# Output projection of a streaming encoder step: the left weights' split moved into the 48-row stage, the last 48 rows in plain fp32

## The chip, the cores and the metric

The kernel runs on one core of a Trainium2 chip. The metric is device time in microseconds of one execution; a profiled execution also gives its span, from its first to its last instruction.

## What is computed

One layer of a hybrid encoder over a prompt (16 learned rows and 1024 tokens) and 32 new rows of a second stream. Two attention groups share an input projection; their outputs, concatenated, go through ONE output projection with a residual, then a mixture of experts (32, two per token) and a final norm. The change touches the output projection and what lies around it:

```python
mix = token_mixers(sb_q, df_q, keys, q_pos, q_chunk, k_pos, k_chunk, lam, subln_g, lam_init)
h = h + jnp.einsum('btc,cd->btd', mix, w_out)
h = h + hier_moe(rms_norm(h, norm_ffn_g), w_group, b_group, w_router, b_router, w_gate, w_up, w_down)
```

`w_out` is 1024 x 1024, all of it float32. The 1072 rows make eight tiles of 128 and a last one of 48 (32 new rows, 16 prompt rows).

## The kernel before, in words

`build` runs the stages one after the other, each a block that all engines enter together: `project` (input projection), `attend` (attention of the eight full tiles), `stacked` (attention of the last 48 rows), `mix_out` (output projection, norm, router logits), `route`, `experts`, `combine`. Within a block each engine runs its own list of instructions in the order of the code, and semaphores tie the lists together; there is no planner.

**The 48-row stage, `stacked`.** Six jobs: two for the 16 prompt rows (jobs 0 and 1, the only ones here that read the prompt keys `kT_sb` and `kT_df`), four for the 32 new rows over the 2048 cached keys. A job makes scores on PE, weights on ACT and DVE, then `weigh`: PE transposes the weights by groups of four key tiles, ACT or DVE copies each group to SBUF (`keep_w`), PE multiplies it with the values. The left 512 columns of `w_out` are loaded in the middle of this stage (L1221), into the place of dead queries.

**The output projection, `mix_out`.** A product with an fp32 matrix is made of three reduced matmuls: x and w are each split into a high part (a copy to the fp32r type by ACT) and a low part (the difference, by DVE), and hi·hi, hi·lo, lo·hi add up in PSUM. So a tile of 128 rows and 512 output columns takes 8 chunks x 3 matmuls. `split_w(i)` splits a half of one column half of the weights: i = 0, 1 the left, 2, 3 the right, whose two pieces are loaded at the start of this stage (L1628). `sub(t)` is a small norm of each head of the second group, tile t: squares on ACT, a power on POOL, the product on DVE. Then PE transposes those four chunks (`transpose(("m", t))`), ACT and DVE take them to SBUF as hi and lo (`keep_T`); the first group's four chunks lie transposed in `mixT_sb` already. `outputs(t, n)` are the matmuls of column half n.

PE's list opens with `outputs(0, 0, 0)` (tile 0, left half, the four chunks that need no transpose), `transpose(("m", 0))`, `outputs(0, 0, 1)`, `outputs(0, 1, 0)`, `transpose(("m", 1))`, `outputs(0, 1, 1)`. Then comes for t = 1 to 9: transpose of tile t + 1, left half of tile t, transposes of the normed tile t - 1 (`"x"`), right half of tile t, router logits of tile t - 1. DVE's list in turn t: `keep_T` of both, `sub(t + 2)`, `residual(t)` (L1796, adds the input rows), `normalise(t)`, `keep_logits(t - 1)`; in turn 7 it also takes `decide`, the choice of experts for the first seven tiles:

```python
            if t < NT:
                residual(t)
                normalise(t)
            if t >= 1:
                keep_logits(t - 1)
            if t == DECIDED:
                dve.wait_ge(r_kept, DECIDED)
                then(decide(nc.vector, then, g, pr, 0, DECIDED))
```

So `keep_T(("x", 7))` and `residual(8)`, which come in turn 8, stand behind `decide` on DVE.

Of the kernel before, what the change touches and what calls it, by code (L numbers as in the profile page):

```python
# [22 lines left out]
P = 128  # L23
# [5 lines left out]
ALU = mybir.AluOpType  # L29
# [32 lines left out]
RING = 5  # L62
DECIDED = 7
EARLY = 2
NOWHERE = float(1 << 20)
# [50 lines left out]
def build(nc, A):  # L116

    with ExitStack() as keep:
# [18 lines left out]
        with ExitStack() as att:  # L137
            for n in ("sb", "df"):
                g["kT_" + n] = sb(att, "kT_" + n, [P, HP, NPR])
# [6 lines left out]
            g["mixT_sb"] = g["qT_sb"]  # L146
            with ExitStack() as qs:
# [958 lines left out]
def stacked(nc, A, g, st, sb, sem):  # L1106
# [277 lines left out]
    def _(act):  # L1384
# [28 lines left out]
        def keep_o(j):  # L1413
# [17 lines left out]
            last.then_inc(o_kept, 1)  # L1431

        keep_sticks(0)
        keep_keys("sb", range(NKT // 2))
# [12 lines left out]
        keep_o(3)  # L1447
        softmax_exp(5)
        keep_o(4)
        keep_w(5)  # L1450
# [3 lines left out]
    def _(dve):  # L1454
# [15 lines left out]

        def keep_w(j):
            for n in range(len(groups(j))):
# [46 lines left out]
        keep_maps(5)  # L1519
        keep_w(4)  # L1520
        fold(5)
# [24 lines left out]
def mix_out(nc, A, g, st, sb, sem):  # L1546
# [7 lines left out]
    w = [g["w_out"], sb(st, "w_out_right", [P, KC, 512])]  # L1554
    wh = [sb(st, f"wo_hi{n}", [P, KC, 512], F32R) for n in range(2)]
    wl = [sb(st, f"wo_lo{n}", [P, KC, 512], F32R) for n in range(2)]
    mh = [sb(st, f"mT_hi{i}", [P, KC, P], F32R) for i in range(2)]
    ml = [sb(st, f"mT_lo{i}", [P, KC, P], F32R) for i in range(2)]
    wr = sb(st, "wr", [P, KC, NG + NE])
    bias = sb(st, "bias", [P, NG + NE])  # L1560
# [36 lines left out]
    def x_loads(t):  # L1597
        return sum(2 if s in (0, FULL) else 1 for s in range(t % 2, t + 1, 2))

# [7 lines left out]
    def _(sp):  # L1607
# [7 lines left out]
        def load_x(t):  # L1615
            if t == 0:
                sp.dma_start(h[0:META, 0, :], A["meta_tokens"]).then_inc(x_in[0], 16)
                sp.dma_start(h[META:P, 0, :], x_rows[0:P - META, :]).then_inc(x_in[0], 16)
            elif t < FULL:
                sp.dma_start(h[:, t, :], x_rows[P * t - META:P * t + P - META, :]).then_inc(x_in[t % 2], 16)  # L1620
            else:
                sp.dma_start(h[0:NS, t, :], xs_rows).then_inc(x_in[t % 2], 16)
                sp.dma_start(h[NS:LAST, t, :], x_rows[SEQ - TAIL:SEQ, :]).then_inc(x_in[t % 2], 16)

# [57 lines left out]
    def _(act):  # L1682
# [8 lines left out]
        def split_w(i):  # L1691

            n, c = i // 2, slice(4 * (i % 2), 4 * (i % 2) + 4)
            if i == 2:
                act.wait_ge(w_right_in, 16)
            else:
                act.wait_ge(g["w_out_in"], 16 * (n + 1))
            nc.scalar.activation(wh[n][:, c, :], w[n][:, c, :], ACT.Copy).then_inc(w_hi_ready, 1)

# [3 lines left out]
        def keep_T(use):  # L1703
# [9 lines left out]
            elif use[0] == "m":  # L1713
                hi = mh[use[1] % 2][:, :, 0:m].rearrange("p (n c) m -> p n c m", n=2)
                nc.scalar.activation(hi, psT[:, :, 0:4 * m].rearrange("p n (c m) -> p n c m", c=4),
                                     ACT.Copy).then_inc(T_act, 1)
# [33 lines left out]
    def _(dve):  # L1750
# [16 lines left out]
        def split_w(i):  # L1767
            n, c = i // 2, slice(4 * (i % 2), 4 * (i % 2) + 4)
            dve.wait_ge(w_hi_ready, i + 1)
            nc.vector.tensor_tensor(wl[n][:, c, :], w[n][:, c, :], wh[n][:, c, :].bitcast(F32),  # L1770
                                    ALU.subtract).then_inc(w_lo_ready, 1)

        def keep_T(use):
            u = use_of[use]
            m = rows_of(use[1])
            if use[0] == "m":
                dve.wait_ge(T_act, u + 1)
# [14 lines left out]
        def residual(t):  # L1792
            m = rows_of(t)
            dve.wait_ge(y_full, t + 1)
            dve.wait_ge(x_in[t % 2], 16 * x_loads(t))
            nc.vector.tensor_tensor(h[0:m, t, :], psY[0:m, t % 2, :], h[0:m, t, :], ALU.add).then_inc(h_ready, 1)  # L1796

# [56 lines left out]
    def _(pe):  # L1854
# [17 lines left out]
        def outputs(t, n, half=None):  # L1872
# [9 lines left out]
            for c in range(KC) if half is None else range(4 * half, 4 * half + 4):  # L1882
                if t == 0 and c % 4 == 0:
                    pe.wait_ge(w_lo_ready, 2 * n + c // 4 + 1)
                for x, y, first, final in ((mh, wh, c == 0, False), (mh, wl, False, False),
# [26 lines left out]
        for t in range(1, NT + 1):  # L1912
            if t < NT - 1:
                transpose(("m", t + 1))
            if t < NT:
                outputs(t, 0)
            transpose(("x", t - 1))
            if t < NT:
                outputs(t, 1)
            router(t - 1)  # L1920


# [681 lines left out]
```

## Time and profile before

| what | value |
|---|---|
| median of 3 runs | 1229.74 us (1226.48 to 1232.94) |
| the profiled execution | 1230.24 us, span 1228.4 us |
| mean granted TensorE clock | 0.941 |
| busy PE / DVE / ACT / POOL | 89% / 43% / 38% / 21% of the span |
| stage `mix_out` in the span | about 690.9 to 838 us |

Granted clock 1.00 is 2.4 GHz, 0.50 is 1.2 GHz. In rows of the timeline the first number is the start, the second the time to the end of the last of the xN instructions, and the bracket says how long the engine sat idle before it and which instruction ended that. Matmuls are pipelined, so the step from one start to the next tells more than a duration.

### The profile page before, as it was taken

The numbers are of one execution on the slowest core, as the hardware profiler recorded it, in microseconds if no ns is written. First come the engines' busy times: TensorE is split into PE (matmuls) and PEld (weight loads), VectorE is DVE, ScalarE is ACT, GpSimd is POOL, SyncE is SP. The second block draws the span as 40 slices with busy tenths as digits, with TensorE's granted clock in tenths as the row PEclk, the third lists the DMA queues.
The fourth block names the chain that finished last, engine by engine and source line by source line (L and its number), as shares of the span: only waits on it lengthen the run. The fifth ranks groups of instructions, "written<-read, shape, count | busy, mean of one in ns | idle before, by whom it ended". The sixth has DMA issues, their size and how long they took to land. (4 is left out here: it accounts for less than half of the span.)

```text
span 1228.4 us, 19461 instructions
## 1 busy us (share of the span) xinstructions
PE 1095.3 (89%) x6987; PEld 698.2 (57%) x6988; DVE 528.4 (43%) x975; ACT 471.9 (38%) x892; POOL 252.9 (21%) x358
## 2 busy tenths in 40 slices
PE   4999999999879999999789689992899999799936
PEld 3878778787646666666556578872333333233312
DVE  3541212303355777777354354456223232223317
ACT  4330320212135676766453322211543443344412
POOL 1000101110022334677000021201122222122113
PEclk8999999999979999999897799995899999899968
DMA  5331312310050000000475642105999999999447
GB/s 187 105 114 43 107 52 106 115 50 12 29 178 10 10 10 10 10 11 10 173 248 168 183 127 104 47 35 224 388 388 338 346 390 412 386 402 381 182 185 281
DMA packets 65878, 201.33 MB, mean 164 GB/s; under 512 B 10201, under 2 KB 18521, under 8 KB 57616
## 3 DMA queue, kind: packets, MB, share of 16 engines
q1 hardware_dynamic: 54720, 169.63, 37.6%
q0 software_dynamic: 11088, 30.75, 6.5%
q8 instruction: 46, 0.75, 0.3%
q14 instruction: 24, 0.20, 0.0%
HBM read 176.11 MB, written 32.37 MB: 170 GB/s over the span
## 5 line engine op out<-in xcount | busy, mean ns | idle before, releaser
L2296 PE MATMUL psG<-w_gu,xgT 128*64 x384 | 179.4, 611 | 13.1 <-DVE xgT L2405 8.4
L2298 PE MATMUL psG<-gu_right,xgT 128*64 128x512 f32 x384 | 179.4, 611 | 0.0
L601 PE MATMUL psP<-w_hi,xn_hi 128*128 128x512 f32 x384 | 152.9, 398 | 0.0
L601 PE MATMUL psP<-w_hi,xn_lo 128*128 128x512 f32 x384 | 151.0, 393 | 0.0
L601 PE MATMUL psP<-w_lo,xn_hi 128*128 128x512 f32 x384 | 150.5, 392 | 0.0
L2347 ACT ACTIVATE gu_right<-w_gu 128x1024 f32 x100 | 102.3, 1050 | 49.5 <-DMA w_gu<-in_w_up 29.5
L2296 PEld LDWEIGHTS psG<-w_gu,xgT 128*64 128x64 f32 x384 | 51.5, 140 | 116.8 <-issue 116.8
L376 ACT ACTIVATE nat<-psP 128x512 f32<-128x512 f32 x48 | 28.6, 595 | 208.3 <-PE psP L601 208.3
L2314 PE MATMUL psYe<-w_dn,hT 128*64 x192 | 89.1, 607 | 2.4 <-DVE dn_right L2418 2.4
L1049 DVE TENSOR_TENSOR_SCAN E<-E,edge 128x257 f32<-128x257 f32 (+7 forms) x32 | 82.0, 2561 | 20.5 <-POOL E L779 20.5
L2316 PE MATMUL psYe<-dn_right,hT 128*64 128x512 f32 x192 | 89.1, 607 | 0.0
L601 PEld LDWEIGHTS psP<-w_hi,xn_hi 128*128 128x128 f32 x384 | 72.2, 188 | 15.6 <-issue 0.8
L601 PEld LDWEIGHTS psP<-w_hi,xn_lo 128*128 128x128 f32 x384 | 72.2, 188 | 15.3
L601 PEld LDWEIGHTS psP<-w_lo,xn_hi 128*128 128x128 f32 x384 | 72.2, 188 | 14.9
L2397 DVE TENSOR_TENSOR ex<-psG,ex 128x256 f32<-128x256 f32 x24 | 10.2, 424 | 156.8 <-ACT ex L2361 156.8
L784 POOL TENSOR_TENSOR rZ<-Z,minus_one 128x2 f32<-128x2 f32 x32 | 54.0, 1687 | 105.9 <-ACT Cb L1005 105.9
L1887 PE MATMUL psYm<-wo_hi,mT_hi 128*128 128x512 f32 (+1 forms) x144 | 59.6, 414 | 9.8 <-DVE wo_lo L1770 8.3
L1887 PE MATMUL psYm<-wo_lo,mT_hi 128*128 128x512 f32 (+1 forms) x144 | 57.7, 401 | 0.0
L1887 PE MATMUL psYm<-wo_hi,mT_lo 128*128 128x512 f32 (+1 forms) x144 | 57.7, 401 | 0.0
L2411 DVE COPY y<-psYe 128x1024 f32<-128x1024 f32 x24 | 29.4, 1223 | 63.0 <-PE psYe L2316 63.0
L878 PE MATMUL psZd<-kT_df,qT_df 64*128 64x336 f32 (+9 forms) x216 | 47.5, 518 | 9.7 <-DVE Cb L1070 8.7
L915 PE MATMUL psO<-v_df,wTd 128*64 128x128 f32 (+1 forms) x688 | 50.4, 287 | 6.0 <-DVE qT_sb L1055 3.6
(325 smaller groups left out, 1962.7 us busy)
## 6 DMA issues: line engine op xcount, KB each, us to landing
w_gu<-in_w_gate SPq DMA_DIRECT2D x32, 1024.0 KB, 8.8
w_gu<-in_w_up SPq DMA_DIRECT2D x32, 1024.0 KB, 9.0
w_dn<-in_w_down SPq DMA_DIRECT2D x32, 1024.0 KB, 8.9
y<-expert_rows SPq DMA_DIRECT2D x16, 512.0 KB, 11.2
w<-in_w_in SPq DMA_DIRECT2D x6, 1024.0 KB, 5.2
qT_df<-in_w_in SPq DMA_DIRECT2D x6, 1024.0 KB, 7.6
Kc<-in_cache_sb_k SPq DMA_DIRECT2D x4, 1024.0 KB, 5.8
Vc<-in_cache_sb_v SPq DMA_DIRECT2D x8, 512.0 KB, 7.6
```

The lines of the kernel that those rows point to most:

```text
L601: last = nc.tensor.matmul(psP[:, u % NPS, :], x[:, c, tok], y[:, c, :], start=first, stop=final)
L784: nc.gpsimd.tensor_tensor(rZ[:, 2 * j:2 * j + 2], Z[:, 2 * j:2 * j + 2], minus[:, :], ALU.pow) \
L878: last = nc.tensor.matmul(scores_of(j, c)[:, h, 0:b - a], g["qT_df"][d, r, m0:m0 + P], g["kT_df"][d, r, a:b], start=True, stop=(b <= m0))
L915: last = nc.tensor.matmul(psO[q, 0:DFV], wTd[0:m, x, q], val, start=(x == 0), stop=(x == len(tiles) - 1))
L1049: nc.vector.tensor_tensor_scan(u[:, ::-1], u[:, ::-1], edge[:, EDGE - n:EDGE + n + 1], 1.0, ALU.mult, ALU.max).then_inc(scanned, 1)
L1887: last = nc.tensor.matmul(psY[0:m, t % 2, 512 * n:512 * n + 512], x[t % 2][:, c, 0:m], y[n][:, c, :], start=first, stop=final)
L2296: nc.tensor.matmul(psG[0:HALF_T, :].rearrange("p (o g f) -> p o g f", o=1, g=2), xgT[:, c, 0:HALF_T], gu5[:, ds(left % RING, 1), :, c, :], ...
L2298: last = nc.tensor.matmul(psG[HALF_T:P, :].rearrange("p (g f) -> p g f", g=2), xgT[:, c, HALF_T:P], gu_right[:, :, c, :], start=first, sto ...
L2314: nc.tensor.matmul(psY[0:HALF_T, n:n + 1, :], hT[:, c, 0:HALF_T], dn4[:, ds(left % RING, 1), c, cols], start=first, stop=final)
L2316: last = nc.tensor.matmul(psY[HALF_T:P, n, :], hT[:, c, HALF_T:P], dn_right[:, c, cols], start=first, stop=final)
L2347: nc.scalar.activation(gu_right[:, :, c, :].unsqueeze(1), gu5[:, ds(right % RING, 1), :, c, :], ACT.Copy).then_inc(gu_copied, 1)
L2411: nc.vector.tensor_copy(y[:, :], psY[:, :, :].rearrange("p n f -> p (n f)")).then_inc(y_kept, 1)
```

## The change

The prompt keys are dead after job 1 of the 48-row stage. They are moved to fixed places on the right side of SBUF, and the high and low parts of the left weights are laid over them. ACT makes the eight high pieces (128x512 each) after job 5's exponential, DVE the eight low pieces in two groups of four between the copies of job 4. In `mix_out` ACT and DVE split the right half alone; the order of the rest of their lists is kept but for `sub(0)`, which ACT had between the two left pieces. PE's first matmul waits for the eight low pieces, its left matmuls no longer wait piece by piece.

The last tile of 48 rows is no longer split. Its transposes are copied to `m_last` in plain fp32 (four chunks by ACT, four by DVE), and `outputs_last` multiplies it with the raw weights: per chunk two matmuls, the left column half into PSUM rows 0 to 47, the right into rows 64 to 111. It is put at the end of turn 7, ahead of the transposes of normed tile 7, where the 24 + 24 split matmuls of turn 8 stood around those transposes. The residual of that tile becomes two instructions, and the right columns of its input rows are loaded to rows 64 to 111 (four DMAs for two).

```diff
@@ stacked, ACT
+        def split_left():
+            act.wait_ge(g["w_out_in"], 16)
+            act.wait_ge(qk_full, chunk_of[(1, len(chunks(1)) - 1)] + 1)
+            for c in range(KC):
+                nc.scalar.activation(g["wo_hi_left"][:, c, :], g["w_out"][:, c, :], ACT.Copy) \
+                    .then_inc(g["left_hi_ready"], 1)
...
         softmax_exp(5)
+        split_left()
         keep_o(4)
@@ stacked, DVE
+        def split_left(pieces):
+            if 0 in pieces:
+                dve.wait_ge(qk_full, chunk_of[(1, len(chunks(1)) - 1)] + 1)
+            for c in pieces:
+                dve.wait_ge(g["left_hi_ready"], c + 1)
+                nc.vector.tensor_tensor(g["wo_lo_left"][:, c, :], g["w_out"][:, c, :],
+                                        g["wo_hi_left"][:, c, :].bitcast(F32), ALU.subtract) \
+                    .then_inc(g["left_lo_ready"], 1)
...
-        keep_w(4)
+        keep_w(4, range(0, 2))
+        split_left(range(0, KC // 2))
+        keep_w(4, range(2, 3))
+        split_left(range(KC // 2, KC))
+        keep_w(4, range(3, len(groups(4))))
@@ mix_out, ACT
         keep_sticks(0).then_inc(first_kept, 1)
+        sub(0)
         split_w(0)
-        sub(0)
+        keep_T(("m", 0))
         split_w(1)
-        keep_T(("m", 0))
-        split_w(2)
-        split_w(3)
         sub(1)
@@ mix_out, DVE
-        split_w(0)
         dve.wait_ge(gsub_in, 16)
         then(nc.vector.tensor_scalar(gsub[:, :], gsub[:, :], 1.0 - LAM_INIT, None, ALU.mult))
         sub(0)
+        split_w(0)
+        keep_T(("m", 0))
         split_w(1)
-        keep_T(("m", 0))
-        split_w(2)
-        split_w(3)
         sub(1)
@@ residual
+            for n in range(2):
+                cols, r = slice(512 * n, 512 * n + 512), slice(HALF_T * n, HALF_T * n + m)
+                last = nc.vector.tensor_tensor(h[0:m, t, cols], psY[r, t % 2, cols], h[r, t, cols], ALU.add)
@@ mix_out, PE
+        def outputs_last():
+            t, u = FULL, use_of[("m", FULL)]
+            pe.wait_ge(T_act, u + 1)
+            pe.wait_ge(T_dve, u + 1)
+            pe.wait_ge(h_ready, t - 1)
+            for c in range(KC):
+                for n in range(2):
+                    r = HALF_T * n
+                    last = nc.tensor.matmul(psY[r:r + LAST, t % 2, 512 * n:512 * n + 512], m_last[:, c, :],
+                                            w[n][:, c, :], start=(c == 0), stop=(c == KC - 1))
+            last.then_inc(y_full, 1)
...
             router(t - 1)
+            if t == FULL - 1:
+                outputs_last()
```

Three places show how the instructions stand.

ACT at the start of `mix_out`, before. `junk<-mixt` are the squares of `sub`, `mT_hi<-psTm` is `keep_T`.

```order
L1701 ACTIVATE mT_hi<-qT_sb 128x512
L1698 ACTIVATE wo_hi<-w_out 128x2048 [waits w_out_in]
L1687 ACTIVATE junk,ss<-mixt 128x128 [waits mix_in0]
L1687 ACTIVATE junk,ss<-mixt 128x128 x3
L1698 ACTIVATE wo_hi<-w_out 128x2048 [waits w_out_in]
L1711 ACTIVATE mT_hi<-psTm 128x512 [waits m_T_full]
L1698 ACTIVATE wo_hi<-w_out_right 128x2048 [waits w_right_in]
L1698 ACTIVATE wo_hi<-w_out_right 128x2048 [waits w_out_in]
```

The same place in the change.

```order
L1730 ACTIVATE mT_hi<-qT_sb 128x512
L1716 ACTIVATE junk,ss<-mixt 128x128 [waits mix_in0]
L1716 ACTIVATE junk,ss<-mixt 128x128 x3
L1727 ACTIVATE wo_hi_right<-w_out_right 128x2048 [waits w_right_in]
L1740 ACTIVATE mT_hi<-psTm 128x512 [waits m_T_full]
L1727 ACTIVATE wo_hi_right<-w_out_right 128x2048 [waits w_out_in]
```

The first right piece, with its wait for the load, now stands ahead of `keep_T` of tile 0; before, both right pieces stood behind it.

DVE at the same place in the change; `mT_lo<-psTm` is its part of `keep_T`.

```order
L1860 TENSOR_TENSOR mT_lo<-qT_sb,mT_hi 128x512 [waits m_first_kept,dve_own]
L1863 TENSOR_SCALAR gsub<-gsub 128x128 [waits gsub_in]
L1790 SCALAR_TENSOR_TENSOR mixt<-mixt,rs,gsub 128x128 [waits sub_rs,dve_own]
L1790 SCALAR_TENSOR_TENSOR mixt<-mixt,rs,gsub 128x128 x3
L1796 TENSOR_TENSOR wo_lo_right<-w_out_right,wo_hi_right 128x2048 [waits wo_hi_ready]
L1814 TENSOR_TENSOR mT_lo<-psTm,mT_hi 128x512 [waits m_T_act]
L1796 TENSOR_TENSOR wo_lo_right<-w_out_right,wo_hi_right 128x2048 [waits wo_hi_ready]
```

Here too a right piece stands ahead of `keep_T` of tile 0, in the place of the second left one.

DVE in job 4 of the 48-row stage, in the change.

```order
L1477 COPY wT<-psT 128x4x64 [waits s_pv,s_T_full] x2
L1494 TENSOR_TENSOR wo_lo_left<-w_out,wo_hi_left 128x512 [waits left_hi_ready,s_qk_full]
L1494 TENSOR_TENSOR wo_lo_left<-w_out,wo_hi_left 128x512 [waits left_hi_ready] x3
L1477 COPY wT<-psT 128x4x64 [waits s_pv,s_T_full]
L1494 TENSOR_TENSOR wo_lo_left<-w_out,wo_hi_left 128x512 [waits left_hi_ready] x4
L1477 COPY wT<-psT 128x4x64 [waits s_pv,s_T_full]
```

The four copies stood one behind the other before; two of them now wait behind four subtractions each.

DVE at the end of `mix_out`, in the change, from the end of `decide`.

```order
L2007 TENSOR_TENSOR M<-ef,const 128x224
L1819 COPY xT<-psTm 128x512 [waits m_T_full,dve_own]
L1831 TENSOR_TENSOR h<-psYm,h 48x512 [waits xr_in0,y_full]
L1831 TENSOR_TENSOR h<-psYm,h 48x512
L1843 SCALAR_TENSOR_TENSOR xn<-h,rs,gffn 48x1024 [waits m_T_full,xn_stored0,h_rs]
```

The order is that of before; the residual of 48x1024 has become two of 48x512.

## Rows read from the trace of the kernel before

**Rows 1.** --windows: stretch, length, busy by engine (instructions), granted clock, DMA share, GB/s.

```profile
664.00:680.00 16.00, 16.00 (x106) 13.36 (x106) 3.46 (x12) 2.65 (x4) 0.00 (x0) 0.50 0.31 99
692.00:700.00 8.00, 4.16 (x10) 3.32 (x11) 5.93 (x8) 4.45 (x10) 1.62 (x2) 0.50 0.91 280
718.00:721.00 3.00, 3.00 (x9) 2.35 (x8) 1.49 (x1) 1.57 (x4) 0.75 (x2) 0.52 0.81 262
730.00:814.00 84.00, 84.00 (x460) 72.07 (x459) 37.82 (x56) 21.81 (x69) 14.26 (x28) 1.00 0.20 71
```

**Rows 2.** Timeline, PE, start of the output projection.

```profile
695.84 0.77 PE L1887 MATMUL psYm<-wo_hi,mT_hi 128*128 128x512 f32 x1 [7.89 <-DVE wo_lo L1770]
...
700.79 0.60 PE L1868 MATMUL psTm<-const,mixt 128*128 128x128 f32 x4
702.85 0.47 PE L1887 MATMUL psYm<-wo_hi,mT_hi 128*128 128x512 f32 x1 [1.46 <-ACT mT_hi L1711]
...
710.73 0.66 PE L1868 MATMUL psTm<-const,mixt 128*128 128x128 f32 x4 [1.43 <-DVE mixt L1764]
...
716.30 0.66 PE L1868 MATMUL psTm<-const,mixt 128*128 128x128 f32 x4 [2.16 <-DVE mixt L1764]
```

**Rows 3.** Timeline, ACT, the same stretch.

```profile
693.70 0.31 ACT L1687 ACTIVATE junk<-mixt 128x128 bf16<-128x128 f32 x1 [0.33 <-DMA mixt<-mix_scratch]
...
701.42 0.60 ACT L1711 ACTIVATE mT_hi<-psTm 128x512 fp32r<-128x512 f32 x1 [4.64 <-PE psTm L1868]
701.91 3.71 ACT L1698 ACTIVATE wo_hi<-w_out_right 128x2048 fp32r<-128x2048 f32 x2
```

**Rows 4.** Timeline, DVE, the same stretch.

```profile
691.67 0.69 DVE L1824 TENSOR_TENSOR mT_lo<-qT_sb,mT_hi 128x512 fp32r<-128x512 f32 x1 [0.20 <-ACT mT_hi L1701]
...
696.95 1.14 DVE L1764 SCALAR_TENSOR_TENSOR mixt<-mixt,rs,gsub 128x128 f32<-128x128 f32 x4 [0.60 <-POOL rs L1658]
...
702.05 0.69 DVE L1784 TENSOR_TENSOR mT_lo<-psTm,mT_hi 128x512 fp32r<-128x512 f32 x1 [1.76 <-ACT mT_hi L1711]
703.85 4.49 DVE L1770 TENSOR_TENSOR wo_lo<-w_out_right,wo_hi 128x2048 fp32r<-128x2048 f32 x2 [1.11 <-ACT wo_hi L1698]
709.53 1.14 DVE L1764 SCALAR_TENSOR_TENSOR mixt<-mixt,rs,gsub 128x128 f32<-128x128 f32 x4 [1.19 <-POOL rs L1658]
```

**Rows 5.** Right weights: DMA issues from 691.7 to 692.2; then the tile `w_out_right`.

```profile
w_out_right<-in_w_out SPq DMA_DIRECT2D x1, 1024.0 KB, 7.1
...
L1628 SPq DMA_DIRECT2D w_out_right<-in_w_out x2: 427/467/507, 691.8 to 692.3; - x2
...
DMA to landing us min/median/max: 7.1/8.3/9.6
```

**Rows 6.** Timeline, 48-row stage, jobs 4 and 5, DVE and then ACT.

```profile
671.32 0.42 DVE L1464 COPY wT<-psT 128x256 f32<-128x256 f32 x1 [3.33 <-PE psT L1303]
675.08 0.42 DVE L1464 COPY wT<-psT 128x256 f32<-128x256 f32 x1 [3.33 <-PE psT L1303]
...
679.42 0.55 ACT L1430 ACTIVATE mix<-psO 32x128 f32<-32x128 f32 x2 [12.01 <-PE psO L1328]
```

**Rows 7.** Timeline, PE, last 48 rows, and plain fp32 pairs elsewhere (L584, input projection).

```profile
79.65 1.94 PE L584 MATMUL psP<-w,xn_last 128*48 128x256 f32 x16
...
816.30 0.41 PE L1887 MATMUL psYm<-wo_hi,mT_hi 128*48 128x512 f32 x1
...
821.92 1.03 PE L1868 MATMUL psTm<-const,xn 128*128 128x128 f32 x8
```

**Rows 8.** Timeline, DVE, end of the output projection.

```profile
814.79 1.22 DVE L1796 TENSOR_TENSOR h<-psYm,h 128x1024 f32<-128x1024 f32 x1 [4.80 <-PE psYm L1887]
...
827.38 0.69 DVE L1789 COPY xT<-psTm 128x512 f32<-128x512 f32 x1
828.58 1.22 DVE L1796 TENSOR_TENSOR h<-psYm,h 48x1024 f32<-48x1024 f32 x1 [0.51 <-PE psYm L1887]
```

More of the change, by code:

```diff
@@ L63 @@
 DECIDED = 7
+KT_SB_AT = 196320
 EARLY = 2
@@ L146, in build @@
             g["mixT_sb"] = g["qT_sb"]
+            for n, part, at in (("sb", "wo_hi_left", KT_SB_AT), ("df", "wo_lo_left", KT_SB_AT - 4 * HP * NPR)):
+                g["kT_" + n] = w_out_stack.enter_context(nc.sbuf_tensor("kT_" + n, [P, HP, NPR], F32, side="right"))
+                g[part] = nc.alloc_sbuf_tensor_at(part, [P, KC, 512], F32R, offset=at)
+            for n in ("left_hi_ready", "left_lo_ready"):
+                g[n] = sem(w_out_stack, n)
             with ExitStack() as qs:
@@ L1469, in keep_keys, with keep_w @@
                     keep_keys_on(dve, copy, ("k", grp, n)).then_inc(T_dve, 1)
-        def keep_w(j):
-            for n in range(len(groups(j))):
+        def keep_w(j, some=None):
+            for n in some or range(len(groups(j))):
                 if not by_scalar(("w", j, n)):
                     keep_w_on(dve, copy, ("w", j, n)).then_inc(T_dve, 1)
+        def split_left(pieces):
[6 more added lines that the diff above has]
+                    .then_inc(g["left_lo_ready"], 1)
         def sticks(j):
@@ L1554, in mix_out @@
     w = [g["w_out"], sb(st, "w_out_right", [P, KC, 512])]
-    wh = [sb(st, f"wo_hi{n}", [P, KC, 512], F32R) for n in range(2)]
-    wl = [sb(st, f"wo_lo{n}", [P, KC, 512], F32R) for n in range(2)]
+    wh = [g["wo_hi_left"], sb(st, "wo_hi_right", [P, KC, 512], F32R)]
+    wl = [g["wo_lo_left"], sb(st, "wo_lo_right", [P, KC, 512], F32R)]
     mh = [sb(st, f"mT_hi{i}", [P, KC, P], F32R) for i in range(2)]
     ml = [sb(st, f"mT_lo{i}", [P, KC, P], F32R) for i in range(2)]
+    m_last = sb(st, "mT_last", [P, KC, LAST])
     wr = sb(st, "wr", [P, KC, NG + NE])
@@ L1597, in x_loads @@
     def x_loads(t):
-        return sum(2 if s in (0, FULL) else 1 for s in range(t % 2, t + 1, 2))
+        return sum({0: 2, FULL: 4}.get(s, 1) for s in range(t % 2, t + 1, 2))
     def first_chunk(t):
@@ L1621, in load_x @@
             else:
-                sp.dma_start(h[0:NS, t, :], xs_rows).then_inc(x_in[t % 2], 16)
-                sp.dma_start(h[NS:LAST, t, :], x_rows[SEQ - TAIL:SEQ, :]).then_inc(x_in[t % 2], 16)
+                for row, cols in ((0, slice(0, 512)), (HALF_T, slice(512, D))):
+                    sp.dma_start(h[row:row + NS, t, cols], xs_rows[:, cols]).then_inc(x_in[t % 2], 16)
+                    sp.dma_start(h[row + NS:row + LAST, t, cols], x_rows[SEQ - TAIL:SEQ, cols]) \
+                        .then_inc(x_in[t % 2], 16)
         load_mix(0)
@@ L1691, in split_w @@
         def split_w(i):
-            n, c = i // 2, slice(4 * (i % 2), 4 * (i % 2) + 4)
-            if i == 2:
+            c = slice(4 * i, 4 * i + 4)
+            if i == 0:
                 act.wait_ge(w_right_in, 16)
             else:
-                act.wait_ge(g["w_out_in"], 16 * (n + 1))
-            nc.scalar.activation(wh[n][:, c, :], w[n][:, c, :], ACT.Copy).then_inc(w_hi_ready, 1)
+                act.wait_ge(g["w_out_in"], 32)
+            nc.scalar.activation(wh[1][:, c, :], w[1][:, c, :], ACT.Copy).then_inc(w_hi_ready, 1)
         def keep_sticks(t):
@@ L1775, in keep_T @@
             m = rows_of(use[1])
-            if use[0] == "m":
+            if use == ("m", FULL):
+                dve.wait_ge(T_full, u + 1)
+                nc.vector.tensor_copy(m_last[:, 4:8, :],
+                                      psT[:, 1, 0:4 * m].rearrange("p (c m) -> p c m", c=4)).then_inc(T_dve, 1)
+            elif use[0] == "m":
                 dve.wait_ge(T_act, u + 1)
@@ L1795, in residual @@
             dve.wait_ge(x_in[t % 2], 16 * x_loads(t))
-            nc.vector.tensor_tensor(h[0:m, t, :], psY[0:m, t % 2, :], h[0:m, t, :], ALU.add).then_inc(h_ready, 1)
+            if t < FULL:
+                nc.vector.tensor_tensor(h[0:m, t, :], psY[0:m, t % 2, :], h[0:m, t, :], ALU.add).then_inc(h_ready, 1)
+                return
+            for n in range(2):
+                cols, r = slice(512 * n, 512 * n + 512), slice(HALF_T * n, HALF_T * n + m)
+                last = nc.vector.tensor_tensor(h[0:m, t, cols], psY[r, t % 2, cols], h[r, t, cols], ALU.add)
+            last.then_inc(h_ready, 1)
         def normalise(t):
@@ L1882, in outputs @@
             for c in range(KC) if half is None else range(4 * half, 4 * half + 4):
-                if t == 0 and c % 4 == 0:
-                    pe.wait_ge(w_lo_ready, 2 * n + c // 4 + 1)
+                if t == 0 and n == 0 and c == 0:
+                    pe.wait_ge(g["left_lo_ready"], KC)
+                elif t == 0 and n == 1 and c % 4 == 0:
+                    pe.wait_ge(w_lo_ready, c // 4 + 1)
                 for x, y, first, final in ((mh, wh, c == 0, False), (mh, wl, False, False),
@@ L1914, in _ @@
                 transpose(("m", t + 1))
-            if t < NT:
+            if t < FULL:
                 outputs(t, 0)
             transpose(("x", t - 1))
-            if t < NT:
+            if t < FULL:
                 outputs(t, 1)
             router(t - 1)
+            if t == FULL - 1:
+                outputs_last()
 def decide(V, then, g, pr, a, b):
```

8 lines of the change are left out of this document (3 added, 5 removed).

## The prediction

> **What bounds the kernel now.** I read the stretches first. From 730 to 814 us PE is busy all the time at the full clock [rows 1]: once the output projection runs, it is bound by PE, and a shift at its start goes through to its end. So two places are left to look at. The first is the start, in the timeline of PE: it sits idle for 7.89 us until the low part of the left weights is there, then 1.46 us for tile 0's high part, and 1.43 and 2.16 us for the small norms of tiles 1 and 2 [rows 2]; the first 12 matmuls also run at half the clock (0.50 from 692 to 700 us [rows 1]). The second is the end, in the timeline of DVE: from 814.79 us on it works through residual 7, norm 7, `decide` and the copy of tile 7, and meets PE's product of the last 48 rows only at 828.58 us, where it has waited 0.51 us for it [rows 8]. The reader should see there that PE is not what the end waits for.
>
> Steps between matmuls: the 24 split matmuls of the last tile's left half take 821.92 - 816.30 = 5.62 us, 0.234 us each, at the full clock [rows 7]. The first twelve took 700.79 - 695.84 = 4.95 us [rows 2] where 2.81 would do, 2.1 us lost to the low clock.
>
> **The split in the 48-row stage.** ACT gets eight pieces of 128x512. A piece costs about a quarter of the 128x2048 one (3.71 / 2 = 1.86 us [rows 3]), 0.5 us, so 4 to 4.5 us. ACT sits idle for 12.01 us until 679.42 us, from the end of job 5's exponential at 667.4 us on [rows 6]: cost nothing. DVE's eight pieces take 0.62 each (the right ones 4.49 / 2 for four times the size [rows 4], and a little for the start), 2.5 us for four. They fill the gaps before the copies at 671.32 and 675.08 us, which are 3.33 us each [rows 6]. 0.8 us is left in each, so this costs nothing too. The cover is thin and is made by PE's low clock (0.50 from 664 to 680 us [rows 1]); were it gone, each gap would shrink by half to about 1.7 us, and two delays of 0.8 us would reach PE, which waits for these copies: 1.7 us. Below nothing there is no gain, since no wait of that stage is removed. I take 0.
>
> **The start of the output projection, step by step.** PE's first twelve matmuls need only tile 0's first four chunks, whose low part DVE has at 691.67 + 0.69 = 692.36 us [rows 4]. So PE begins at 692.5 instead of 695.84 us, 3.3 us earlier, and is through by 697.6 us at half the clock. The gain would last if the next step came earlier by as much. It does not:
>
> - Tile 0's small norm hangs on its load (ACT starts at 693.70 us after waiting for a DMA [rows 3]) and on POOL, until DVE ends at 696.95 + 1.14 = 698.09 us [rows 4]. ACT's left piece was beside that path, so this stays. PE's transposes start at 698.2 us instead of 700.79, and are over by 699.2.
> - ACT, however, now has the first right piece ahead of `keep_T` of tile 0. Its load is issued at 691.8 us and lands 7.1 us later [rows 5], at 698.9. The split takes 1.9 us, until 700.8, and only then ACT copies tile 0 (0.60 [rows 3]), until 701.4.
> - DVE has the low part of that right piece ahead of its own `keep_T`: from 700.85 for 2.25 us until 703.1, then 0.69 us [rows 4]. PE goes on at 703.9 us, where before it went on at 702.85 [rows 2]. The removed wait has come back as this one, 1.1 us longer at its end.
> - From there 24 matmuls stand ahead of tile 1's transposes. Nothing else holds them: the first right piece is ready; tile 1's norm follows ACT's second right piece, which lands at 692.3 + 9.6 = 701.9 us [rows 5] and is split by 703.8. From the end of the splits to DVE's product were 709.53 - 705.62 = 3.9 us before [rows 3, 4], so now it is done by 708.9. At the full clock PE is there at 703.9 + 24 x 0.234 = 709.5 us, 1.2 earlier than the 710.73 of before [rows 2]; with eight to ten of them at half the clock 711.1 to 711.6, 0.4 to 0.9 later.
>
> Which clock? PE sits idle for 4.7 us ahead of 703.9. Before, gaps of 1.46 and 1.43 us left the clock up, and after the next of 2.16 us it was down (0.52 from 718 to 721 us, with PE at work again [rows 1, 2]); after 7.89 us it was down from the start. So I take it as down, and for its price the 1.6 us that 3.4 us at half the clock cost, between the 1.4 of the stretch from 718 to 721 and the 2.1 of the first twelve matmuls. Tile 1's transposes then start 0.4 us later than before. Tile 2's come 716.30 - 710.73 = 5.57 us behind them through ACT, POOL and DVE [rows 2], as before, and from there on PE is without gaps. Term: +0.4, between -1.2 and +0.9.
>
> **The last 48 rows.** 48 split matmuls go (48 x 0.234 = 11.2 us of PE), 16 plain fp32 ones come. The input projection has such pairs: 16 of 256 columns, two halves side by side, in 1.9 us [rows 7], so 16 of 512 in 3.7 us, and 7.4 if the halves do not run beside each other. The Trainium skill (FP8 and Floating Point Precision, TensorE Precision Notes) has it that true fp32 takes four passes through the array, which speaks against this trade. By that page, at 0.234 us for a pass and with the halves side by side, the 16 would be an estimated 7.5 us of PE; the row does not agree with it, and the sum would be the same by either, since what hides the 3.7 us hides the 7.5 too. PE starts them at 816.3 us, at the place of the old ones [rows 7], and has them by 820 us, or by 824 at the price of halves one after the other. But DVE adds that tile only after `decide` and the copy of tile 7, at 827.38 + 0.69 = 828.07 us [rows 8]. All that PE saves beyond the 0.51 us wait lies beside DVE's list, which loses nothing there. Two residuals of half the width cost some 0.07 us more than one of 1.22. Norm 7's transposes come earlier and wait for DVE's copy anyway; router 7 runs after that copy, perhaps at the low clock, inside DVE's 4 us chain for tile 8. The two more DMAs are issued a turn ahead on an empty queue. Term: -0.45 us, between 0 and -0.5.
>
> **Sum.** 1230.24 + 0.4 - 0.45 = 1230.2 us for the profiled execution. That stands 0.5 us above the median of the runs, so I forecast 1229.7 us: no change.
>
> **Rivals.**
>
> *The clock stays up over the gap at the start.* For it: the two gaps of 1.4 us; against it: the third. Then -1.2 - 0.45: 1228.6 us, 1228.1 on the scale of the median. Chance 0.2.
>
> *PE's savings count in full*, as if PE bounded both places: 3.3 us at the start and 11.2 - 3.7 = 7.5 at the end, 1218.9 us for the profiled execution, 1218.4 for the median. By the four passes of the Trainium skill's page named above this rival would come out 3.8 us later. For it speaks PE's 89% of the span. Against it: a load that lands at 698.9 us does not care when PE began, and DVE's 0.51 us. Chance 0.05.
>
> *Slower: the low clock holds through all 24 matmuls.* Place: PE from 703.9 us. Clock 0.50 lasted 16 us from 664 to 680 us with PE busy, if with short matmuls [rows 1]. Each matmul then takes twice its 0.234 us, tile 1's transposes start at 703.9 + 24 x 0.43 = 714.2 us, 3.5 later than before. It decides from the ninth low matmul on (the forecast has eight): there the start has lost, at 0.2 us each, its 1.2 us and what the end gains. 1229.74 + 3.5 - 0.45 = 1232.8 us. Chance 0.1.
>
> *DVE's pieces delay job 4*, because the clock is up there in this kernel: 1231.4 us. Chance 0.05.
>
> *The halves do not run side by side*, so that the change isn't what it says: 7.4 us of PE, still hidden, the same 1229.7 us. It is part of the forecast's case, which has 0.6.
>
> **How the numbers follow.** A measurement of this kernel can tell about 0.5%, 6.1 us, from no change. Only the case of PE's full savings passes that on the fast side, and I give 0.06 with what I haven't thought of; on the slow side it takes the low clock and a late load together (a right piece that lands like the second one, 9.6 us, adds 2.5), 0.04. No change: 0.9. The range reaches to the rival with the clock up and to the one with it down, and lets in what the runs of before spread around their median: 1226 to 1233.2 us.
>
> **What would show it.** In the profile of after: PE's first output matmul near 692.5 us; the right split on ACT ending near 700.8 and PE's second start near 703.9 us at a granted clock of 0.5; tile 1's transposes near 711; job 4's copies on DVE at the old times; the 16 plain matmuls within 4 us, and DVE's residual of the last tile with no wait ahead, right behind its copy of tile 7. Wrong would be: the right load landing much earlier than 698.9 us, which frees the start; copies of job 4 that are late; or a residual that begins well before `decide` ends, which the order of DVE's list excludes.

## The result and the profile after

| what | the change | before, beside it |
|---|---|---|
| median of 7 runs | 1238.37 us (1233.34 to 1240.89) | 1229.74 us (1225.65 to 1232.94) |
| ratio | 1.0083, interval 1.0052 to 1.0114 | |
| the profiled execution | 1238.70 us, span 1236.9 us | 1230.24 us, span 1228.4 us |
| mean granted clock | 0.931 | 0.941 |

Slower by 0.8%, where no change was forecast, and outside the range. One thing has to be known for all numbers below: executions of one and the same kernel lie up to some 20 us apart (before, on one chip: 1218.54 to 1237.64 us), and one stage takes part in that, as will be seen. The ratios below leave out executions more than 1.5% above the fastest of their kernel, and they are not quotients of the medians beside them.

The first lines of the page of the changed kernel: busy time by engine, then the granted clock in 40 slices.

```profile
PE 1103.5 (89%) x6971; PEld 703.7 (57%) x6972; DVE 528.8 (43%) x981; ACT 472.6 (38%) x898; POOL 252.1 (20%) x358
...
PEclk8999999999979999999897689995899999899968
```

The shares tell nothing new. So I laid the two traces side by side by stage. The span grew by 8.49 us. Of that, 1.17 us had come before the 48-row stage, ahead of which the change alters no instruction but the place of the prompt keys, and 1.19 us came after the residual of the last tile. The opening of the output projection cost 0.28 us more, its end 0.54 less. The whole rest, 6.4 us, lies in the 48-row stage: from the start of its first score matmul to the start of its last value product it took 98.27 us instead of 91.85. The view of stretches of the changed kernel shows why (columns as in [rows 1]).

```profile
664.00:680.00 16.00, 16.00 (x108) 13.15 (x106) 9.48 (x24) 6.28 (x10) 0.00 (x0) 0.50 0.24 78
680.00:695.00 15.00, 15.00 (x102) 12.67 (x102) 1.06 (x3) 1.30 (x4) 0.00 (x0) 0.50 0.22 63
```

PE is busy all the time in both lines and at half the clock in both. Before, the first stretch was low too [rows 1], but at 680 us the clock came back:

```profile
680.00:688.00 8.00, 7.96 (x100) 6.89 (x99) 1.06 (x3) 0.77 (x2) 0.00 (x0) 1.00 0.26 76
```

The first weight transposes of job 5, the same in both kernels (x16 counts trace records, and each of these fp32 matmuls leaves two, so they are eight), show the price; the timeline of PE, first of before, then of the changed kernel:

```profile
679.30 2.27 PE L1303 MATMUL psT<-R,zs 128*128 128x64 f32 x16
```

```profile
680.47 3.68 PE L1308 MATMUL psT<-R,zs 128*128 128x64 f32 x16
...
695.14 0.41 PE L1333 MATMUL psO<-vnew_df,wT 32*32 32x128 f32 x4
```

The pieces of the split are no late work there. DVE's timeline in the changed kernel, which answers to [rows 6]:

```profile
669.27 2.50 DVE L1494 TENSOR_TENSOR wo_lo_left<-w_out,wo_hi_left 128x512 fp32r<-128x512 f32 x4
672.49 0.42 DVE L1477 COPY wT<-psT 128x256 f32<-128x256 f32 x1 [0.72 <-PE psT L1308]
672.83 2.49 DVE L1494 TENSOR_TENSOR wo_lo_left<-w_out,wo_hi_left 128x512 fp32r<-128x512 f32 x4
676.24 0.42 DVE L1477 COPY wT<-psT 128x256 f32<-128x256 f32 x1 [0.92 <-PE psT L1308]
```

Four pieces take 2.5 us, and 0.72 and 0.92 us of the gap are left: the copies still wait for PE, not PE for them.

The start of the output projection, PE and then ACT and DVE, which answer to [rows 2 to 4]:

```profile
699.98 0.80 PE L1923 MATMUL psYm<-wo_hi_left,mT_hi 128*128 128x512 f32 x1 [4.43 <-DVE mT_lo L1860]
...
705.34 0.66 PE L1902 MATMUL psTm<-const,mixt 128*128 128x128 f32 x4
711.08 0.76 PE L1923 MATMUL psYm<-wo_hi_left,mT_hi 128*128 128x512 f32 x1 [5.08 <-DVE mT_lo L1814]
...
718.62 0.60 PE L1902 MATMUL psTm<-const,mixt 128*128 128x128 f32 x4
724.14 0.66 PE L1902 MATMUL psTm<-const,mixt 128*128 128x128 f32 x4 [2.15 <-DVE mixt L1790]
```

```profile
706.10 1.91 ACT L1727 ACTIVATE wo_hi_right<-w_out_right 128x2048 fp32r<-128x2048 f32 x1 [3.51 <-DMA w_out_right<-in_w_out]
708.03 0.60 ACT L1740 ACTIVATE mT_hi<-psTm 128x512 fp32r<-128x512 f32 x1
```

```profile
699.23 0.69 DVE L1860 TENSOR_TENSOR mT_lo<-qT_sb,mT_hi 128x512 fp32r<-128x512 f32 x1 [0.20 <-ACT mT_hi L1730]
...
708.04 2.29 DVE L1796 TENSOR_TENSOR wo_lo_right<-w_out_right,wo_hi_right 128x2048 fp32r<-128x2048 f32 x1 [2.76 <-ACT wo_hi_right L1727]
710.25 0.68 DVE L1814 TENSOR_TENSOR mT_lo<-psTm,mT_hi 128x512 fp32r<-128x512 f32 x1
```

The stage stands 7.56 us later than before (DVE's first product at 699.23 for 691.67 us [rows 4]). Less that, every mark is where the prediction had it: first matmul 692.4 (forecast 692.5), right split over at 700.5 (700.8), second start 703.5 (703.9), tile 1's transposes at 711.06 (711 to 711.6). ACT waits 3.51 us for the right load, and PE's second idle time, 5.08 us, hangs on it through DVE's product. The clock in the stretch behind it, and in the long one that follows, answers to [rows 1]:

```profile
709.00:715.00 6.00, 3.92 (x9) 3.14 (x10) 4.82 (x6) 2.98 (x9) 2.13 (x2) 0.50 1.03 263
740.00:822.00 82.00, 82.00 (x441) 69.93 (x440) 36.80 (x54) 21.20 (x69) 14.26 (x28) 1.00 0.20 73
```

The end, PE and then DVE, which answers to [rows 7, 8]:

```profile
824.52 0.63 PE L1936 MATMUL psYm<-w_out,mT_last 128*48 128x512 f32 x1
824.53 0.63 PE L1936 MATMUL psYm<-w_out_right,mT_last 128*48 128x512 f32 x1
...
831.52 1.09 PE L1902 MATMUL psTm<-const,xn 128*128 128x128 f32 x8
```

```profile
834.38 0.69 DVE L2007 TENSOR_TENSOR M<-ef,const 128x224 bf16<-128x224 f32 x2
835.11 0.69 DVE L1819 COPY xT<-psTm 128x512 f32<-128x512 f32 x1
835.72 1.38 DVE L1831 TENSOR_TENSOR h<-psYm,h 48x512 f32<-48x512 f32 x2
```

PE has the last rows at 831.5 us, 4.2 us before DVE comes to them, and the residual has no wait ahead of it. The halves do run side by side (starts 0.01 us apart).

### The profile page after: what moved, and what is told of

It is laid out like the page before. It is cut to its first block and busy times, and to the rows that moved or that the text cites. A ratio compares the mean times of both kernels' runs of the same rounds, so it can differ in the third digit from the quotient of the medians.

```text
span 1236.9 us, 19445 instructions
## 1 busy us (share of the span) xinstructions
PE 1103.5 (89%) x6971; PEld 703.7 (57%) x6972; DVE 528.8 (43%) x981; ACT 472.6 (38%) x898; POOL 252.1 (20%) x358
## 5 line engine op out<-in xcount | busy, mean ns | idle before, releaser
L2447 DVE TENSOR_TENSOR ex<-psG,ex 128x256 f32<-128x256 f32 x24 | 10.2, 425 | 158.7 <-ACT ex L2411 158.7
L2364 PEld LDWEIGHTS psYe<-w_dn,hT 128*64 128x64 f32 x192 | 24.7, 139 | 48.7 <-issue 48.7
L2417 ACT ACTIVATE hT<-psH 128x256 f32<-128x256 f32 x24 | 9.2, 384 | 111.9 <-PE psH L2329 111.9
L2348 PEld LDWEIGHTS psG<-gu_right,xgT 128*64 128x64 f32 x384 | 51.6, 140 | 0.0
```

The costliest lines, as they stand in the source:

```text
L2348: last = nc.tensor.matmul(psG[HALF_T:P, :].rearrange("p (g f) -> p g f", g=2), xgT[:, c, HALF_T:P], gu_right[:, :, c, :], start=first, sto ...
L2364: nc.tensor.matmul(psY[0:HALF_T, n:n + 1, :], hT[:, c, 0:HALF_T], dn4[:, ds(left % RING, 1), c, cols], start=first, stop=final)
```

## The experiments

Two theories at first. A: the split's pieces on ACT and DVE make the 48-row stage longer by themselves. B: how long the clock stays low in that stage differs from execution to execution, in either kernel, and the 0.8% is that. A third, C, is named as a possibility in the expectation of `f_after` (worth up to 1.7 us) and took its full form after the second round: the pieces cost nothing while the clock is low there, but when it is up they make PE wait, and the clock falls behind the wait.

### First round: both kernels again, and each half of the change alone

`b_again` is the kernel before, `a_again` the changed kernel, with no edit. `left_only` is the changed kernel with the last 48 rows as before:

```diff
-            if t < FULL:
+            if t < NT:
                 outputs(t, 0)
...
-            if t == FULL - 1:
-                outputs_last()
```

`last_only` is the kernel before with `m_last`, `outputs_last`, the two half residuals and the four loads of the change, and no split moved:

```diff
-            if t < NT:
+            if t < FULL:
                 outputs(t, 0)
...
+            if t == FULL - 1:
+                outputs_last()
```

**b_again**

> The kernel before, unchanged, once more. Job 5 of the 48-row stage ran at the full clock in the first profile (low stretch 664 to 680 us). Theory A (the split pieces in job 4 keep the clock low): low stretch ends near 680 us again, about 1230 us. Theory B (it is chance from run to run in which of both kernels the clock rises): a fair part of the runs near 1236 us, and the profile may show the low stretch going on to about 694 us.

**a_again**

> The changed kernel, unchanged, once more. Theory A: the clock stays at 0.50 from 664 to about 694 us again, about 1238 us. Theory B: a fair part of the runs near 1232 us, and the profile may show the clock rising near 680 us.

**left_only**

> The left split in the 48-row stage and the order at the start of the output projection as in the change; the last 48 rows with split weights as before. Theory A: low clock until about 694 us, 1238 to 1239 us, 0.5 us slower than the change. If the loss came from the plain fp32 rows or their place: about 1230 us.

**last_only**

> The kernel before with the last 48 rows alone in plain fp32, in their new place; the split of all weights stays in the output projection. Theory A: low stretch ends near 680 us, 1229 to 1229.5 us, 0.5 us under before, because DVE sets the end. If the plain rows or their two more DMAs cost what was lost: 1236 us or more.

Measured, each against 35 runs of before on the same chip (median 1229.9 us):

| | median us | ratio, interval | 48-row stage in its profile |
|---|---|---|---|
| b_again | 1230.98 | 1.0014, 0.9981 to 1.0047 | 91.57 us |
| a_again | 1229.48 | 1.0005, 0.9979 to 1.0032 | 90.13 us |
| left_only | 1233.96 | 1.0021, 0.9995 to 1.0048 | 94.73 us |
| last_only | 1230.05 | 0.9992, 0.9968 to 1.0016 | 97.86 us |

The 0.8% did not come back in `a_again`: the same code took 1238.37 us in one set and 1229.48 in another. And `last_only`, which has no split in the 48-row stage, was profiled in an execution with the same long low stretch. Its stretches:

```profile
664.00:680.00 16.00, 16.00 (x110) 13.22 (x106) 4.46 (x16) 2.12 (x2) 0.00 (x0) 0.50 0.25 83
680.00:695.00 15.00, 15.00 (x102) 12.62 (x98) 1.06 (x3) 1.30 (x4) 0.00 (x0) 0.51 0.18 58
```

So the 31 us low stretch needs no split: A isn't required for it, and B has one profile in its favour. Whether the split makes such a stretch more frequent, a single profile can't say. `left_only`, at 1233.96 us, met neither of its two forecasts (1238 to 1239 us, or about 1230). Its profile shows something else. In that execution the clock was up when PE came to the weights of job 4, and the timeline of PE, and the stretches, read:

```profile
673.19 1.07 PE L1333 MATMUL psO<-Vc,wT 128*32 128x128 f32 x16 [1.14 <-DVE wT L1477]
...
675.92 1.07 PE L1333 MATMUL psO<-Vc,wT 128*32 128x128 f32 x16 [1.56 <-DVE wT L1477]
```

```profile
664.00:672.00 8.00, 7.20 (x72) 5.79 (x72) 5.41 (x15) 4.52 (x8) 0.00 (x0) 1.00 0.25 77
672.00:680.00 8.00, 5.30 (x52) 4.69 (x52) 4.95 (x13) 2.37 (x6) 0.00 (x0) 0.83 0.61 198
680.00:688.00 8.00, 8.00 (x53) 6.66 (x52) 0.42 (x1) 0.38 (x1) 0.00 (x0) 0.50 0.05 10
```

At the full clock PE is through with a group before DVE is through with four pieces, waits 1.14 and 1.56 us for DVE's copies, and behind these waits the clock is down. That is theory C.

### Second round: the clock held up ahead of job 4

Both kernels get three plain fp32 matmuls in PE's idle time of 2.4 us just ahead of the low stretch, and `f_best` also an exchange at the start of the output projection. `a_third` is the changed kernel once more.

```diff
                 c = chunk_of[(j, n)]
+                if (j, n) == (5, 3):
+                    for _ in range(3):
+                        nc.tensor.matmul(psT[:, unit_of[("w", 4, 0)] % NT_, :], g["ident"], kTc[:, 0, 0:512],
+                                         start=True, stop=True)
...
         sub(0)
+        keep_T(("m", 0))
         split_w(0)
-        keep_T(("m", 0))
         split_w(1)
```

The first part is in all three of `f_before`, `f_after` and `f_best`, the second in `f_best` alone (on ACT and on DVE).

**f_before**

> The kernel before, with three more plain fp32 matmuls of 512 columns on PE in job 5's scores, ahead of the wait for chunk 3, where PE sits idle for about 2.4 us just before the granted clock falls to 0.50. Their products feed nothing. Theory B (the clock's low stretch in the 48-row stage, 17 to 31 us long by the execution, sets that stage's length in either kernel): if PE is busy there the clock stays at 1.00 from 664 to 695 us, the stage gets some 5 to 8 us shorter, and the time is about 1222 us with less spread. If the low clock comes from the short matmuls themselves and not from the gap, nothing changes: 1230 us, or 1 us more for the added matmuls.

**f_after**

> The changed kernel with the same three matmuls at the same place; their products feed nothing. Theory B: the stage is as short as in the other kernel with these matmuls, and the two stand within 1 us of each other, about 1222 us. Theory A (the split's pieces on ACT and DVE make the stage longer by themselves): it stays 3 us or more above the other kernel with these matmuls. A third possibility, named in the prediction: with the clock up, DVE's gaps shrink and the pieces delay job 4's copies, which is worth up to 1.7 us.

**f_best**

> The changed kernel with the three matmuls and, at the start of the output projection, keep_T of tile 0 ahead of the first right piece on ACT and on DVE. PE's second start then hangs on tile 0's norm for the transposed part only, and the left half's other twelve matmuls run before it waits for the right weights. If the right weights' load bounds the start (as the prediction has it), tile 1's transposes come about 2 us earlier than without the exchange, and the time is 2 us under the changed kernel with the three matmuls: about 1220 us. If the clock falls again in the gap that is left, nothing is won.

**a_third**

> The changed kernel once more, unchanged. Theory B: between 1229 and 1234 us, its profiled execution at about 1227 us with a low stretch of some 14 us in the 48-row stage or at 1234 to 1239 us with one of about 31 us. If the change itself costs 0.8%, the median is 1238 us again, and at least 6 us over the kernel before on the same chip.

Measured on one chip, before there 1230.47 us (35 runs):

| | median us | ratio, interval | 48-row stage in its profile |
|---|---|---|---|
| f_before | 1225.59 | 0.9966, 0.9941 to 0.9990 | 84.24 us |
| f_after | 1233.47 | 1.0039, 1.0007 to 1.0071 | 94.63 us |
| f_best | 1234.76 | 1.0025, 0.9993 to 1.0057 | 95.01 us |
| a_third | 1233.56 | 1.0035, 1.0010 to 1.0060 | 92.20 us |

The stretches of `f_before`, then of `f_after`:

```profile
664.00:672.00 8.00, 8.00 (x102) 7.01 (x101) 3.38 (x12) 2.12 (x2) 0.00 (x0) 1.00 0.48 133
672.00:680.00 8.00, 8.00 (x100) 7.23 (x98) 1.06 (x3) 1.30 (x4) 0.00 (x0) 1.00 0.46 142
```

```profile
664.00:672.00 8.00, 6.78 (x80) 5.95 (x79) 5.86 (x14) 6.28 (x10) 0.00 (x0) 1.00 0.43 132
672.00:680.00 8.00, 6.52 (x42) 5.40 (x44) 2.50 (x8) 0.92 (x3) 0.00 (x0) 0.55 0.49 141
680.00:688.00 8.00, 8.00 (x56) 6.59 (x54) 0.42 (x1) 0.38 (x1) 0.00 (x0) 0.50 0.01 2
```

With the matmuls the clock stays up to the end of the stage in the kernel before, and the stage is 7.6 us shorter than in its first profile (the median, 1225.59 us, stays above the forecast of about 1222). In the changed kernel the same matmuls win nothing. The timelines of PE and DVE of `f_after` show where it is lost:

```profile
670.74 1.07 PE L1337 MATMUL psO<-Vc,wT 128*32 128x128 f32 x16 [1.14 <-DVE wT L1481]
...
673.48 1.92 PE L1337 MATMUL psO<-Vc,wT 128*32 128x128 f32 x16 [1.57 <-DVE wT L1481]
```

```profile
667.86 2.50 DVE L1498 TENSOR_TENSOR wo_lo_left<-w_out,wo_hi_left 128x512 fp32r<-128x512 f32 x4 [1.85 <-ACT wo_hi_left L1446]
670.27 0.42 DVE L1481 COPY wT<-psT 128x256 f32<-128x256 f32 x1
670.60 2.49 DVE L1498 TENSOR_TENSOR wo_lo_left<-w_out,wo_hi_left 128x512 fp32r<-128x512 f32 x4
673.01 0.54 DVE L1481 COPY wT<-psT 128x256 f32<-128x256 f32 x2
```

The copies at 670.27 and 673.01 us have no wait in brackets: now DVE is late and PE waits, 2.7 us in two places. The value matmuls behind the second wait then take 1.92 us, at half the clock, where as many at 670.74 took 1.07. The stage loses 10.4 us against `f_before`, of which 2.7 are the waits; I put the rest down to the clock, which is at 0.50 from 672.8 to 689.9 us. These are one profile against one: the executions of `f_after` spread from 1226.6 to 1242.6 us, so the loss need not be the same in each. B alone, by which the two should have been within 1 us, falls too; their medians are 7.9 us apart. A, as first stated, had the size right (3 us or more) but not the condition.

`f_best` was lost twice: it has the same stall in the 48-row stage (waits of 1.14 and 1.57 us again), and its exchange brought tile 1's transposes 2.8 us earlier (10.60 us after tile 0's, for 13.37) but tile 2's only by 0.45. The issues on SP's queue show why:

```profile
700.98 6.21 SPq L1669 DMA_DIRECT2D wr<-in_w_router  x1
707.23 3.93 SPq L1670 DMA_DIRECT2D bias<-in_b_group  x1
...
712.58 0.43 SPq L1644 DMA_DIRECT2D mixt<-mix_scratch  x1
```

Tile 2's load stands at 712.58 us behind the issues of the router's weights and of the biases. The forecast's "about 1220 us" for it was a miss.

### Third round: the pieces put elsewhere

`g_spread` is `f_after` with DVE's pieces spread; `a_spread` has the same edit without the three matmuls:

```diff
-        keep_w(4, range(0, 2))
-        split_left(range(0, KC // 2))
-        keep_w(4, range(2, 3))
-        split_left(range(KC // 2, KC))
+        keep_w(4, range(0, 3))
+        split_left(range(0, 2))
         keep_w(4, range(3, len(groups(4))))
         fold(5)
-        keep_w(5)
+        split_left(range(2, 3))
+        keep_w(5, range(0, 1))
+        split_left(range(3, 6))
+        keep_w(5, range(1, 3))
+        split_left(range(6, 8))
+        keep_w(5, range(3, len(groups(5))))
```

`g_best` is `g_spread` with the exchange of `f_best` and, on SP, tile 2's loads ahead of the router's:

```diff
+        load_mix(2)
+        load_x(2)
         sp.dma_start(wr[:, :, 0:NG], A["w_group"][0].rearrange("(p c) n -> p c n", c=KC)).then_inc(small_in, 16)
...
-        for t in range(2, NT):
+        for t in range(3, NT):
```

`f_last` is `last_only` with the three matmuls.

**g_spread**

> The changed kernel with the three added matmuls, which feed nothing, and DVE's eight split pieces put elsewhere in the 48-row stage: two, one, three and two of them, each group behind a copy that PE has already been given and in a gap of DVE that is longer than the group even at the full clock (gaps of 1.61, 1.42, 2.50 and 2.71 us in the kernel before with the three matmuls, against 0.62 us a piece). Theory C (four pieces in one gap delay a copy of job 4 when the clock is up, PE waits 1.1 to 1.6 us twice, and the clock falls behind that wait): PE has no such wait, the clock stays at 1.00, the stage from the first scores of the stacked jobs to the last product takes 84 to 86 us as in the kernel before with the matmuls, and the time is 1224 to 1226 us, within 1.5 us of that kernel. If the split costs in another way (the weights' new place, ACT's pieces), it stays at 1233 us.

**a_spread**

> The changed kernel with DVE's pieces spread in the same way, without the three matmuls. Theory C: the executions in which the clock stays up through the stage are quick again (1220 to 1226 us, as a quarter of those of the kernel before), the slow ones stay, and the median lies within 1 us of the kernel before, 3 us or so below the changed kernel. If the changed kernel's loss has nothing to do with the pieces' place, the median stays at 1233 us with nothing under 1226.

**g_best**

> The kernel g_spread with the start of the output projection put in another order: keep_T of tile 0 ahead of the right weights' pieces on ACT and DVE, and on SP the loads of tile 2 ahead of those of the router's weights and biases, whose issues hold SP's queue for 11.5 us. Tile 1's transposes came 2.8 us earlier by the exchange alone, and tile 2's only 0.4, because tile 2's load was issued at 712.58 us behind the router's loads. If that is the reason, tile 2's come about 2.8 us earlier too, and the time is 2 to 3 us under g_spread, about 1222 us. If the router's weights then come late for norm 0, 1 us of it is lost.

**f_last**

> The kernel before with the three matmuls and the changed last 48 rows alone (plain fp32, column halves side by side, no split moved). The prediction's step for the last rows gives -0.45 us, so 1225 us, the same as the kernel before with the three matmuls within 1 us. If PE's savings there counted in full it would be 4 to 7 us less, about 1220 us.

Measured on one chip, before there 1230.14 us (35 runs):

| | median us | ratio, interval | 48-row stage in its profile |
|---|---|---|---|
| g_spread | 1225.51 | 0.9966, 0.9948 to 0.9984 | 84.45 us |
| a_spread | 1230.39 | 1.0012, 0.9982 to 1.0041 | 92.78 us |
| g_best | 1220.08 | 0.9933, 0.9910 to 0.9957 | 83.10 us |
| f_last | 1223.15 | 0.9936, 0.9915 to 0.9957 | 83.85 us |

The stretch in which `f_after` fell, and DVE's copies and pieces, in `g_spread`:

```profile
672.00:680.00 8.00, 8.00 (x101) 7.20 (x102) 4.27 (x9) 1.30 (x4) 0.00 (x0) 1.00 0.44 142
```

```profile
668.00 1.28 DVE L1498 TENSOR_TENSOR wo_lo_left<-w_out,wo_hi_left 128x512 fp32r<-128x512 f32 x2
669.69 0.42 DVE L1481 COPY wT<-psT 128x256 f32<-128x256 f32 x1 [0.41 <-PE psT L1312]
...
673.38 1.88 DVE L1498 TENSOR_TENSOR wo_lo_left<-w_out,wo_hi_left 128x512 fp32r<-128x512 f32 x3
675.96 0.42 DVE L1481 COPY wT<-psT 128x256 f32<-128x256 f32 x1 [0.70 <-PE psT L1312]
```

Every copy behind a piece waits for PE again, by 0.4 us and more; PE waits for none, the clock stays at 1.00, and the stage is back at 84.45 us. The same work, the same weights in the same place, another slot on DVE: 10.2 us of the stage. That is theory C's forecast. `a_spread` stands within 1 us of before, as C has it, but its interval also takes in the 1.0035 of `a_third`, and only one of its twelve executions is under 1226 us, where C's forecast was a quarter; by itself it decides nothing.

In `g_best` tile 2's transposes come 2.5 us earlier than in `g_spread` (26.39 us after the last value product of the 48-row stage, for 28.86). PE's idle time ahead of the second start is 1.50 us for 5.30, and the clock is up behind it (1.00 from 697.5 to 705 us). The timeline of PE:

```profile
697.51 0.47 PE L1932 MATMUL psYm<-wo_hi_left,mT_hi 128*128 128x512 f32 x1 [1.50 <-DVE mT_lo L1823]
...
705.98 0.66 PE L1911 MATMUL psTm<-const,mixt 128*128 128x128 f32 x4 [2.09 <-DVE mixt L1799]
...
711.55 0.66 PE L1911 MATMUL psTm<-const,mixt 128*128 128x128 f32 x4 [2.16 <-DVE mixt L1799]
```

At 0.9933 it is the fastest kernel of the study, 10 us under before on the same chip. `f_last`, with far less of the change in it, has nearly the same ratio, and the two intervals don't tell them apart. Nor do the profiles carry all of `g_best`'s lead over `g_spread`: the medians lie 5.4 us apart, the start of the output projection gives 2.5 of it and the 48-row stage 1.35. PE's savings at the end don't count in full in `f_last` either: from tile 2's transposes to the last residual's start it takes 110.56 us, for 112.29 in `f_before`, 1.7 less where PE's work would allow 4. And 0.7 of the 1.7 is not the last rows: it is there already at residual 7 (97.76 us after tile 2's transposes, for 98.50). At tile 2's transposes PE had sat idle for 2.16 us in `f_before` and 2.17 in `f_last`; behind it the clock was at 0.50 from 710.4 to 713.8 us in the first and stayed at 1.00 in the second. The forecast of 1225 us for `f_last` was 1.9 us too high.

## Why the prediction was wrong

**The split in the 48-row stage: the step that failed.** The prediction took the low clock from 664 to 680 us [rows 1] as a property of the kernel, costed the pieces at nothing under that cover, and gave 1.7 us for the case without it, with a chance of 0.05. Both halves were wrong.

- The length of the low stretch isn't fixed. It ended at 680 us in both profiles of before, at 678 in `a_again`, at 695 in the change and in `last_only`. From the first profile to that of the change it is worth 6.4 us of the 8.5, and `last_only` shows it without the split.
- The cover is missing in some executions. Of 124 timed executions of the kernel before 22 took less than 1226 us; of 31 of the change, in three sets, none; of `left_only` none of 12, of `last_only` 2 of 12. That these 22 are the ones with the clock up is argued from `f_before` and not seen: no profile of the unaltered kernel caught one.
- The price without the cover was mis-sized. The two delays were forecast as 0.8 us each and measured at 1.14 and 1.57; but the clock that falls behind them was left out, and with it the difference is 10.4 us in the stage and 7.9 us in the median (`f_after` against `f_before`). `g_spread`, with the waits gone, shows both gone.

What the change itself costs then lies between the sets: 1.0083, 1.0005 and 1.0035 for the same code. I take the last two to be nearer, since they had 12 runs each beside 35 of before, and C explains a loss of that kind; why the first set of seven lay at 1233 us and above to a run, and whether the split makes the long low stretch more frequent, stays open.

**The start of the output projection: right.** Forecast +0.4, measured +0.28. The marks stood within 0.4 us of the text, the clock was at 0.50 behind the idle time as taken, and the removed wait came back as the wait for the right load.

**The last 48 rows: right in what hides them, wrong in a price, and near the number by luck.** Forecast -0.45, measured -0.54 to the end of the residual. That is the sum of two parts. From the start of residual 7 to the end of the last residual it is -0.81 (14.19 us for 15.00): the wait is gone, and norm 7's product on DVE took 2.09 us instead of 2.44, which the text did not have. From tile 2's transposes to residual 7 it is +0.28 (98.77 us for 98.49), which the text did not have either: in this kernel, as in all with the left split moved, a full tile takes 14.04 us instead of 14.01. Why these two changed, no run shows. Then the plain matmuls took 7.0 us of PE (824.52 to 831.52) instead of 3.7. I had read the x16 of [rows 7] as sixteen matmuls; the trace keeps two records of each plain fp32 matmul (32 for the 16 matmuls here), so that line was half of a product. The estimate by the Trainium skill (FP8 and Floating Point Precision, TensorE Precision Notes), four passes for true fp32, was 7.5 us, and the trace agrees with it to within 0.5 us. The sum didn't change, because `decide` hides either.

**The rivals.** PE's savings in full did not happen: DVE's list set the end, as argued (and the sum in the text, 1230.24 - 3.3 - 7.5, is 1219.4 and not 1218.9). The low clock through all 24 matmuls did not happen: it was back at 715.4 us. (That rival's 714.2 us uses 0.43 us a matmul; twice 0.234, as its sentence says, would give 715.1.) That the clock stays up over the gap did not happen in the change; it did in `g_best`, where the gap was 1.5 us.

## What to carry to other kernels

A stretch at the low clock is slack for every engine but PE, and it can vanish: cost work that is put there against the gaps at the full clock too, and count with the delay the clock that may fall behind it. Where one profile shows a stretch at half the clock ahead of or within a stage, look at a second profile before taking its length as given. And put into a gap only as many small pieces as fit it at the full clock, not four into one that is wide only because PE is slow.

## What the runs showed of the hardware

- Two waits of PE of 1.14 and 1.57 us, 1.2 us of work apart, stood ahead of some 17 us at 0.50 (`f_after`: the clock fell at 672.8 us, within the second wait, and PE was busy from 673.5 on); in the change and in `last_only` PE was busy at 0.50 for 31 us. Short matmuls kept PE at work there all the while.
- After an idle time of PE of 2.16 us the clock fell for 3.4 us in `f_before`, and after one of 2.17 us at the same place it did not in `f_last`; after 1.50 us in `g_best` it did not.
- Three matmuls whose products nobody reads, in an idle time of 2.4 us, kept the clock at 1.00 and took 7.6 us off a stage (one profile against one), and 0.34% (0.10 to 0.59) off the kernel before.
- One DMA issue held SP's queue for 6.21 us (the router's weights), the next for 3.93, and a load that was wanted stood behind them.
